# A float32 early up pass for the last frame block, and a float32 down pass for two blocks, in a PEER layer

**Trace summary.** One profiled execution on the slowest core, in us unless ns is written; L12 is line 12 of the kernel. 1 busy time (PEld: TensorE's weight loads), 2 busy tenths in 40 slices (PEclk: granted clock), 3 DMA queues, 4 the chain that ended last, 5 costly groups with the idle time before them and its releaser, 6 DMA issues.

```text
span 1734.2 us, 23540 instructions
## 1 busy us (share of the span) xinstructions
PE 1694.7 (98%) x7845; PEld 1396.2 (81%) x7845; DVE 1105.1 (64%) x2968; ACT 577.1 (33%) x929; POOL 927.0 (53%) x859
## 2 busy tenths in 40 slices
PE   7999999989999999999999999999999999999997
PEld 6877877778888878888888888888888888888886
DVE  4249968445788864444444444444688888888886
ACT  4333225343322322222222222223333333333333
POOL 3644400003354007777777777771777777777710
PEclk9999999999999999999999999999999999999999
DMA  5322231126667645444447544555999999999991
GB/s 162 105 61 58 65 65 55 42 73 219 214 236 255 218 134 145 146 145 145 145 144 244 146 146 146 146 146 165 385 390 376 370 375 361 373 375 362 378 331 49
DMA packets 182674, 351.04 MB, mean 202 GB/s; under 512 B 35600, under 2 KB 118928, under 8 KB 182448
## 3 DMA queue, kind: packets, MB, share of 16 engines
q1 hardware_dynamic: 147776, 282.74, 49.2%
q0 software_dynamic: 34816, 67.41, 10.8%
HBM read 289.04 MB, written 61.02 MB: 202 GB/s over the span
## 4 chain that ended last, share of the span: by engine, by line
PE 63%; DVE 0%; issue 0%; DVEq 0%; ACT 0%
PE psum L404 21%; PE psum L403 21%; PE psum L405 21%; DVE mixed L2095 0%; DVE mixed L2072 0%; DVEq L2019 0%; DVE rstd_final L815 0%; DVE rstd_final L821 0%; DVE rstd_final L817 0%; DVE rstd_final L819 0%; DVE rstd_final L813 0%; ACT rstd_final L2206 0%; DVE rstd_final L2081 0%; DVE rstd_final L2079 0%
## 5 line engine op out<-in xcount | busy, mean ns | idle before, releaser
L2281 POOL DMA_INDIRECT gate_map<-gate_total,gate_at x384 | 403.5, 1051 | 203.8 <-DVE same_expert L2026 113.2
L403 PE MATMUL psum<-x_hi,ts_hi_u 128*128 128x512 f32 x1024 | 399.1, 390 | 4.0 <-PEq L1641 2.3
L404 PE MATMUL psum<-x_lo,ts_hi_u 128*128 128x512 f32 x1024 | 398.4, 389 | 0.0
L405 PE MATMUL psum<-x_hi,ts_lo_u 128*128 128x512 f32 x1024 | 398.4, 389 | 0.0
L1529 DVE TENSOR_TENSOR ts_lo_u<-ts_raw_u,ts_hi_u 128x1024 fp32r<-128x1024 f32 x116 | 142.3, 1226 | 339.5 <-ACT ts_hi_u L1524 336.8
L403 PE MATMUL psum<-v_hi,c_hi 128*128 128x512 f32 x768 | 298.8, 389 | 0.0
L404 PE MATMUL psum<-v_lo,c_hi 128*128 128x512 f32 x768 | 298.8, 389 | 0.0
L405 PE MATMUL psum<-v_hi,c_lo 128*128 128x512 f32 x768 | 298.8, 389 | 0.0
L1560 ACT ACTIVATE ut_out_u<-psum 128x512 f32<-128x512 f32 x128 | 76.5, 598 | 494.1 <-PE psum L405 494.1
L2186 ACT ACTIVATE v_hi<-v_raw 128x1024 fp32r<-128x1024 f32 x128 | 135.8, 1061 | 312.4 <-PE psum L405 312.4
L2269 POOL DMA_INDIRECT sparse_rows<-in_peer_v,v_row x128 | 164.8, 1288 | 123.2 <-DVE sparse_more L2062 34.5
(11 more groups left out here) (251 smaller groups left out, 2307.5 us busy)
## 6 DMA issues: line engine op xcount, KB each, us to landing
ts_raw_u<-in_peer_u SPq DMA_DIRECT2D x128, 512.0 KB
v_raw<-in_peer_v SPq DMA_DIRECT2D x128, 512.0 KB, 6.1
gate_map<-zeros SPq DMA_DIRECT2D x32, 768.0 KB, 6.5
up_acts<-ut_out_u SPq DMA_DIRECT2D x128, 192.0 KB, 1.9
act_in<-up_acts SPq DMA_DIRECT2D x128, 192.0 KB, 6.3
gate_in<-gate_map SPq DMA_DIRECT2D x128, 192.0 KB, 6.8
raw_in<-in_w_in SPq DMA_DIRECT2D x56, 256.0 KB, 2.8
ts_raw_wq<-in_peer_wq SPq DMA_DIRECT2D x16, 512.0 KB, 6.6
```

What stands on the lines that cost most here:

```text
L403: nc.tensor.matmul(out, l_hi, r_hi, start=first, stop=False)
L404: nc.tensor.matmul(out, l_hi, r_lo, start=False, stop=False)
L405: return nc.tensor.matmul(out, l_lo, r_hi, start=False, stop=last)
L2281: nc.gpsimd.indirect_dma_start(gate_cells, bass.IndirectOffsetOnAxis(places["gate_at"][:, b, j:j + 1], 0), dn.total[:, b, j:j + 1], None). ...
```

**Timings so far.**

| what | value |
| --- | --- |
| median of 3 runs (range) | 1740.53 us (1738.93 to 1741.73) |
| the profiled execution, span | 1734.2 us |
| TensorE busy (granted clock 0.998) | 1694.7 us, 98% |
| VectorE / ScalarE / GpSimd busy | 1105.1 / 577.1 / 927.0 us |
| read / written in DRAM | 289.04 / 61.02 MB |

**Computes.**

```python
def peer(x, w_q, sub_keys, u_emb, v_emb):          # x: (512, 1024), u_emb and v_emb: (16384, 1024)
    q = jnp.einsum('nd,dhk->nhk', x, w_q)
    ...                                            # two top-16 lists for each of 8 heads, 128 keys each
    sc, sel = lax.top_k(cand, PEER_TOPK)
    eidx = jnp.take_along_axis(cidx, sel, axis=-1).reshape(N, PEER_HEADS * PEER_TOPK)   # 128 a frame
    gate = jax.nn.softmax(sc, axis=-1).reshape(N, PEER_HEADS * PEER_TOPK).astype(x.dtype)
    ...
    def block(args):                               # blocks of 128 frames
        xk, ek, gk = args
        a = jnp.einsum('nd,ned->ne', xk, u_emb[ek])
        coef = jax.nn.gelu(a, approximate=False) * gk
        return jnp.einsum('ne,ned->nd', coef, v_emb[ek])

def reference(...):
    h = h + token_mixer(rmsnorm(h, norm_mix[l]), w_in[l], w_uv[l], w_out[l])
    h = h + peer(rmsnorm(h, norm_ffn[l]), ...)
    h = rmsnorm(h, norm_final)
    return h[:, N_META:]
```

**Modification.**

- The last frame block (early) gets its up products for tiles 24 to 127 before the up loop: 26 groups of four tiles, 8 float32 matmuls of 512 columns each, without a split. That reads these tiles of `peer_u` (2 MB a group) a second time. The up loop then makes its 24 matmuls of a tile over 384 frames.
- Only two blocks stay dense. Each down tile has four float32 matmuls of 512 columns, without a split; v is loaded in pairs of tiles into a ring of 20, 12 of them before the up loop ends. Gates and activations share one map, read with one load of 256 KB a tile.
- Two blocks are summed by gathered rows: the early one from tile 6 of the up loop, one row a tile, its last 30 rows in the first 20 down tiles; the late one from down tile 26 to 124.
- The scatters fall from 384 to 256, 6 a group of the early pass and the rest in the first 94 tiles of the up loop.

```diff
-DENSE_BLOCKS = NB - 1
+DENSE_BLOCKS = NB - 2
+LATE_BLOCK, EARLY_BLOCK = NB - 2, NB - 1
 DENSE = DENSE_BLOCKS * P
 SLOTS = PEER_HEADS * PEER_TOPK
 ZERO_ROWS = 4
 WQ_RING = 3
 ZERO_STORES = P // ZERO_ROWS
+UP_FRAMES = FRAMES - P
+GROUP = 4
+GROUPS = (NKEYS - ROUTE_TILES) // GROUP
+EARLY_A = ROUTE_TILES * P * P
+EARLY_ROW = (NKEYS - ROUTE_TILES) * P
...
+        map_d = nc.dram_tensor("gate_act_map", (NKEYS, P, 2, DENSE), F32, kind="Internal").ap()
+        late_d = nc.dram_tensor("up_acts_late", (NKEYS, P, P), F32, kind="Internal").ap()
+        early_d = nc.dram_tensor("up_acts_early", (EARLY_A + P * EARLY_ROW, 1), F32, kind="Internal").ap()
...
+        w = FRAMES if n < ROUTE_TILES else UP_FRAMES
         act.wait_ge(self.product_done, n + 1)
         if n >= self.OUT:
             act.wait_ge(self.stored[i], 16 * (n // self.OUT))
-            act.wait_ge(self.sparse_stored[i], 16 * (n // self.OUT))
-        nc.scalar.activation(self.out[:, i], self.bank[n % 2], ACT.Gelu).then_inc(self.bank_read, 1)
-    def store(self, sp, acts_d, acts_s, n):
+            act.wait_ge(self.late_stored[i], 16 * (n // self.OUT))
+            act.wait_ge(self.early_stored[i], 16 * min(n // self.OUT, ROUTE_TILES // self.OUT))
+        nc.scalar.activation(self.out[:, i, 0:w], self.bank[n % 2][:, 0:w], ACT.Gelu).then_inc(self.bank_read, 1)
+    def store(self, sp, map_d, late_d, early_d, n):
         i = n % self.OUT
         sp.wait_ge(self.bank_read, n + 1)
-        sp.dma_start(acts_d[n], self.out[:, i, 0:DENSE]).then_inc(self.stored[i], 16)
-        sp.dma_start(acts_s[n], self.out[:, i, DENSE:FRAMES]).then_inc(self.sparse_stored[i], 16)
-def route(c, x_hi, x_lo, places, expert, gates, zeroed, wq, ut, nc, io, sem, sb, psum, ident, iota, gates_d, acts_d, acts_s, **_):
+        sp.dma_start(map_d[n, :, 1], self.out[:, i, 0:DENSE]).then_inc(self.stored[i], 16)
+        sp.dma_start(late_d[n], self.out[:, i, DENSE:UP_FRAMES]).then_inc(self.late_stored[i], 16)
+        if n < ROUTE_TILES:
+            by_tile = early_d[0:EARLY_A, :].rearrange("(t e f) o -> t e (f o)", t=ROUTE_TILES, e=P)
+            sp.dma_start(by_tile[n], self.out[:, i, UP_FRAMES:FRAMES]).then_inc(self.early_stored[i], 16)
...
+class EarlyTiles:
+    RING = 3
+    def __init__(self, c, sem, sb, psum, banks):
+        self.first = sb("early_tiles", [P, 2, GROUP, KT, P], c=c)
+        self.x = sb("early_x", [P, KT, P], c=c)
+        self.bank = [psum[:, b, :] for b in banks]
+        self.x_done = sem("early_x_done")
+        self.loaded = [sem(f"early_loaded{i}") for i in range(self.RING)]
+        self.product_done = sem("early_product")
+        self.bank_read = sem("early_bank_read")
+    def more_space(self, c, sb):
+        self.third = sb("early_tiles_third", [P, GROUP, KT, P], c=c)
+    def tiles(self, g):
+        return self.third[:] if g % self.RING == 2 else self.first[:, g % self.RING]
+    def load(self, sp, u, g):
+        t = ROUTE_TILES + g * GROUP
+        if g >= self.RING:
+            sp.wait_ge(self.product_done, g - self.RING + 1)
+        sp.dma_start(self.tiles(g), u[t:t + GROUP].rearrange("t p k e -> p t k e")).then_inc(self.loaded[g % self.RING], 16)
+    def product(self, nc, pe, g, done, first, use=0):
+        if first:
+            pe.wait_ge(self.x_done, 1)
+        else:
+            pe.wait_ge(self.bank_read, done - 1)
+        pe.wait_ge(self.loaded[g % self.RING], use * 16 + 16)
+        for k in range(KT):
+            last = nc.tensor.matmul(self.bank[g % 2], self.x[:, k], self.tiles(g)[:, :, k], start=k == 0, stop=k == KT - 1)
+        last.then_inc(self.product_done, 1)
...
+            sp.wait_ge(wq.product_done, SETS)
+            for g in range(2):
+                early.load(sp, io["peer_u"], g)
...
+            dve.wait_ge(wq.product_done, SETS)
+            nc.vector.tensor_tensor(early.x[:], x_hi[:, :, UP_FRAMES:FRAMES].bitcast(F32), x_lo[:, :, UP_FRAMES:FRAMES].bitcast(F32),
+                                    ALU.add).then_inc(early.x_done, 1)
...
+    LOW_V, HIGH_V = 12, 8
+    V_RING = LOW_V + HIGH_V
+    IN_RING = 6
+    COEFS = 4
...
+class SparseSum:
+    RING = 8
+    BODY = 8
+    def __init__(self, name, at, block, rows, more, c, sem, sb):
+        self.at, self.block, self.rows, self.more = at, block, rows, more
...
+    def gather_row(self, nc, pool, places, v_rows, j):
+        r = j % self.RING
+        if j >= self.RING:
+            pool.wait_ge(self.row_added, j - self.RING + 1)
+        nc.gpsimd.indirect_dma_start(
+            self.rows[:, r], None, v_rows,
+            bass.IndirectOffsetOnAxis(places["v_row"][:, self.at, j:j + 1], 0)).then_inc(self.row_in[r], 16)
+    def gather_act(self, nc, places, cells, j):
+        nc.gpsimd.indirect_dma_start(
+            self.picked[:, j:j + 1], None, cells,
+            bass.IndirectOffsetOnAxis(places["act_at"][:, self.at, j:j + 1], 0)).then_inc(self.picked_in[j // self.BODY % 2], 16)
+    def zero_more(self, nc, dve):
+        nc.vector.memset(self.more[:], 0.0).then_inc(self.more_zero, 1)
+        dve.wait_ge(self.more_zero, 1)
+    def weigh(self, nc, dve, gates, body):
+        cols = slice(body * self.BODY, (body + 1) * self.BODY)
+        dve.wait_ge(self.picked_in[body % 2], 16 * self.BODY * (body // 2 + 1))
+        nc.vector.tensor_tensor(self.weight[:, cols], self.picked[:, cols],
+                                gates[:, self.block].rearrange("p h k -> p (h k)")[:, cols], ALU.mult).then_inc(self.weighed, 1)
+        dve.wait_ge(self.weighed, body + 1)
+    def add_row(self, nc, dve, acc, gates, j):
+        if j % self.BODY == 0:
+            self.weigh(nc, dve, gates, j // self.BODY)
+        r = j % self.RING
+        into = acc[:, self.block] if j % 2 else self.more[:]
+        dve.wait_ge(self.row_in[r], 16 * (j // self.RING + 1))
+        if j >= 2:
+            dve.wait_ge(self.row_added, j - 1)
+        nc.vector.scalar_tensor_tensor(out=into, in0=self.rows[:, r], scalar=self.weight[:, j:j + 1], in1=into,
+                                       op0=ALU.mult, op1=ALU.add).then_inc(self.row_added, 1)
...
+    LAST = COEFS
+    late, soon = sums
+    FIRST_ADD = 6
+    UP_ADDS = TILES - FIRST_ADD
+    PER_GROUP = 6
+    LEAD = 1
+    LEFT_BY = 20
+    FIRST_LATE = 26
+    SCATTERS = DENSE_BLOCKS * SLOTS
...
+    def early_by(n):
+        return max(0, n - FIRST_ADD)
+    def scattered_by(n):
+        left = SCATTERS - GROUPS * PER_GROUP
+        return GROUPS * PER_GROUP + min(left, -(-n * left // (TILES - 10)))
+    def early_left_by(e):
+        return UP_ADDS + min(SLOTS - UP_ADDS, e * (SLOTS - UP_ADDS) // LEFT_BY)
+    def late_by(e):
+        return min(SLOTS, max(0, e - FIRST_LATE) * SLOTS // (NKEYS - FIRST_LATE - LAST))
...
             def product(e):
-                i, use = e % RAW, e // RAW + 1
-                dve.wait_ge(act_in[i], 16 * use)
-                dve.wait_ge(gate_in[i], 16 * use)
-                if e >= 2:
-                    dve.wait_ge(c_lo_done, e - 1)
-                nc.vector.tensor_tensor(dn.coef[:, e % 2], dn.act_in[:, i], dn.gate_in[:, i], ALU.mult).then_inc(coef_done, 1)
-            def low(e):
-                i = e % RING
-                dve.wait_ge(v_hi_done, e + 1)
-                nc.vector.tensor_tensor(dn.v_lo[:, i], dn.v_raw[:, e % RAW], dn.v_hi[:, i].bitcast(F32), ALU.subtract).then_inc(v_lo_done, 1)
-                dve.wait_ge(c_hi_done, e + 1)
-                nc.vector.tensor_tensor(dn.c_lo[:, i], dn.coef[:, e % 2], dn.c_hi[:, i].bitcast(F32), ALU.subtract).then_inc(c_lo_done, 1)
...
+                i = e % IN_RING
+                dve.wait_ge(map_in[i], 16 * (e // IN_RING + 1))
+                if e >= COEFS:
+                    dve.wait_ge(down_done, e - COEFS + 1)
+                nc.vector.tensor_tensor(dn.coef[:, e % COEFS], dn.map_in[:, i, 0], dn.map_in[:, i, 1], ALU.mult).then_inc(coef_done, 1)
...
             ut.split_lo(nc.vector, dve, R + 1)
+            soon.zero_more(nc, dve)
+            for m in range(SCATTERS):
+                total_gate(m, *place(m))
             for n in range(TILES):
                 if n + 2 < TILES:
                     ut.split_lo(nc.vector, dve, n + (R + 2))
-                for m in range(n * PER_TILE, min((n + 1) * PER_TILE, DENSE_BLOCKS * SLOTS)):
-                    total_gate(m, *place(m))
-            for e in range(EARLY):
+                for j in range(early_by(n), early_by(n + 1)):
+                    soon.add_row(nc, dve, acc, gates, j)
+            for e in range(COEFS):
                 product(e)
-                low(e)
-            dve.wait_ge(ut.product_done, NKEYS)
-            nc.vector.memset(dn.more[:], 0.0).then_inc(more_zero, 1)
-            dve.wait_ge(more_zero, 1)
-            for e in range(EARLY, NKEYS):
-                product(e)
-                low(e)
-                for j in range(rows_by(e), rows_by(e + 1)):
-                    if j % BODY == 0:
-                        weigh(j // BODY)
-                    add_row(j)
```

(175 more changed lines are left out.)

234 lines of the change are left out of this document (100 added, 134 removed).

**Outcome.** Slower: a run takes 2.3% more time than it did.

The changed kernel takes 1779.0 us (1774.8 to 1785.7), the kernel before 1740.9 us in the same runs: a ratio of 1.0226, 95% interval 1.0203 to 1.0249, 38 us slower. The profiled execution has a span of 1778.1 us.

A forecast was written before the change was run, and what follows sets the result against it. TensorE was taken to bound the kernel in the up and down loops. Savings of 135 and 60 us against 187 us added gave 8 us less; with 4 us of waits, it forecast 1736 us, range 1713 to 1768.

The forecast's parts named there:

- TensorE's own work: Matmul time on TensorE: 135 us off the up loop, 187 us added early, 60 us off the down loop; 8 us less.
- the float32 term: Early pass and down loop: a float32 matmul of 512 columns takes 0.90 us, so 187 us more and 60 us less.
- I expect 4 us of waits: Supply of data, mainly in the down loop: larger packets and the ring of 20 v tiles help, leaving 4 us.
- the slack of six tiles: Up loop: it should just cover GpSimd's two gathers and a scatter in an up tile of 4.1 us.
- The bytes: Down loop: about 176 MB to move in some 450 us, 390 GB/s, against 373 to 389 before; supply may take the gain back.
- The strongest rival: DMA at 373 GB/s, down loop 472 us, GpSimd delaying up-loop rows some 15 us: about 1765 us; chance of slower 0.36.

**Why the prediction was wrong.**

The prediction was 1736 us, range 1713 to 1768: 8 us less of TensorE's own work and 4 us of new waits. The changed kernel took 1779.0 us.

**The main cause.** The kernel is 38 us slower because GpSimd's queue holds TensorE back in the up and the down loop. Where it had 640 indirect DMAs, it now has 768 (256 scatters of gates, 256 gathers of rows, 256 gathers of activations), in a stretch in which TensorE has only 1046 us of work. They need 1.43 us each, 1097 us, and go out from 644 to 1740 us with hardly a pause but the 0.3 us between two. VectorE waits for the rows that come late, and TensorE for VectorE. With the 256 activation gathers left out the kernel took 1737.2 us instead of 1779.0; with 52 scatters moved from the early pass (the up products of the last frame block, ahead of the up loop) into the up loop it took 1826.7 us. Behind it stands a second limit, the bytes of the down loop, which still costs 25 us when GpSimd is relieved: without the activation gathers, cutting the gathered rows to a quarter brought 1737.2 down to 1712.6 us.

**TensorE's own work: right in its mechanism, the float32 term mis-sized.** The prediction took 135 us off the up loop for 384 columns instead of 512; 226 against 172 ns for 2,496 matmuls is 134 us. It priced a float32 matmul of 512 columns at 0.90 us, from a stretch of shorter ones; it measured 0.855 us. So the early pass adds 178 us and not 187, the down loop saves 83 us and not 60, and the gain is about 40 us and not 8. That a gain of nearly this size is in the change is shown: without the activation gathers, with the gathered rows cut to a quarter and with the loads of v spread over ten tiles, the kernel took 1703.8 us, 35 us under the kernel before.

**"I expect 4 us of waits": the step that failed.** The waits and what followed them cost about 78 us. Within it, the sentence that two gathers and a scatter in an up tile of 4.1 us leave GpSimd "almost nothing, and the slack of six tiles should just cover that" was the wrong one. It compared durations without the 0.3 us gap, which it named and did not add (with it, its own figures make 1.04 + 2 x 1.35 + 3 x 0.3 = 4.6 us, more than the tile), and it looked at one tile of the loop and not at the whole row. With the gap, six scatters take 205.9 / 156 x 6 = 7.9 us, more than the 6.8 us of an early group, so GpSimd is 29 us late when the up loop is under way, then has 24 gathers to make before its first regular tile, and never has a pause in which to catch up. The whole row would have told it: by the prediction's own figures and the gap, 256 scatters of 1.34 us and 512 gathers of 1.65 us are 1188 us, against the 187 + 429 + 461 = 1077 us of work that it gave TensorE. Measured, they are 1097 against 1046 us.

**The bytes: the right suspicion, at a wrong size.** The prediction asked for 176 MB in the down loop, 390 GB/s, and doubted that DMA could go past 373 to 389. It went to 398 to 400 with all gathers and to 408 without the activation gathers. But since float32 was faster than assumed, the loop would want 176 MB in 438 us, 402 GB/s, which is just at that ceiling. It does cost time: in the kernel without the activation gathers the down loop took 469 us, and 449 us when the gathered rows were cut to a quarter as well.

**The strongest rival named both limits and underpriced one.** It gave 1765 us: 472 us and the last tiles for the down loop, by the bytes, and 15 us of lateness in the up loop. From its start to the end the down loop took 486 us, and the up loop 42 us more than its own work. The range ended at 1768, eleven under the measured time, because GpSimd was treated there as a surcharge on one loop.

**What a local wait is worth.** The trace of the changed kernel shows a hole at 858 us, VectorE waiting 13.5 us for the first activations, and one near 1063 us, where 6 MB of v are loaded at once and hold up the tiles of u. It is tempting to add them up. With the late start cured by moving 52 scatters behind it the kernel took 1826.7 us, which prices the two together and not the start alone. With the burst spread over ten tiles TensorE made 252 matmuls instead of 208 in the 50 us of the hole, and the kernel took 1787.2 us. The same spreading took 8.7 us off, from 1712.6 to 1703.8, in the kernel whose GpSimd had time over. Why the other came out slower was not found out: its profiled execution is 5 us longer, and its last gather 4 us later.

**What to carry to other kernels.**

When work is moved to rows gathered one by one, count the issues of the whole stretch, multiply by the time from one start to the next (here 1.27 to 1.47 us, not the 0.95 us of the shortest duration), and set that against the new, shorter time of the engine that was the limit. A speed-up of TensorE shortens the time in which the other queues must do the same work, so every queue that had some room before has to be priced anew, GpSimd's and the bytes alike. Two limits of nearly the same height hide each other: test them in a square of four kernels, and do not count on the width of a hole in the trace while another queue sets the pace without a pause.

**What the runs showed of the hardware.**

**An indirect DMA costs GpSimd about the same, from 512 bytes to 512 KB.** Row gathers of 512 KB, of 128 KB and activation gathers of 512 bytes all have a shortest duration of 0.93 to 0.95 us and the gap of 0.3 us; with quarter rows the mean from one start to the next fell only from 1.43 to 1.40 us. The Trainium skill, "Perfetto Trace Analysis", section "DMA Instruction — SWDGE (GPSIMD)", says that the profile ends such an instruction when the descriptors are generated and not when the data has moved. The trace agrees: durations near 1 us, and 10.1 us as the median from issue to landing of the rows.

**The issues grow longer beside a busy VectorE.** The groups of GpSimd in the changed kernel, first from 720 to 800 us, where VectorE does nothing, then from 1400 to 1600 us, where it is busy for more than half of the time:

```profile
L2409 POOL DMA_INDIRECT gate_act_map<-gate_total,gate_at x63 | 60.4, 958 | 20.0 <-issue 17.0 <-DMA gate_act_map<-gate_total,gate_at 2.7 <-PE psum L1623 0.3
...
L2070 POOL DMA_INDIRECT late_rows<-in_peer_v,v_row x68 | 80.5, 1184 | 22.5 <-issue 20.1 <-DVE mixed L2098 2.1 <-DVE late_more L2098 0.3
L2075 POOL DMA_INDIRECT late_act<-up_acts_late,act_at x68 | 77.4, 1138 | 20.7 <-issue 20.7
```

That is 80 / 63 = 1.27 us an issue against 200 / 136 = 1.47 us. The first are scatters and the others gathers, but gathers show it too: nine of them between 855 and 865 us, where VectorE stands still, take 0.94 or 0.95 us each. The timeline near 1505 us has single issues of 1.84 us beside VectorE's sums and 0.94 us between them; not every issue beside a sum is long, those at 866 to 869 us take 0.93 to 0.95 us. The Trainium skill, "Advanced Engine Details and Errata", section "GPSIMD Details", states that GpSimd shares a read and a write interface with VectorE, with conflicts for instructions of two SBUF inputs; the row sums are such instructions, and the longer issues agree with it. No run took VectorE's sums away, so the link is argued and not shown; the bytes alone do not explain it: with quarter rows the mean of a late row gather is 1.10 us (1.20 with full rows), that of an early one 1.17 us (1.10).

**DMA went higher than before.** 408 GB/s over 300 us, with loads of 1 MB and 256 KB beside the row gathers, where the kernel before had 373 to 389. The Trainium skill, "DMA: Bandwidth & Descriptors", section "Specifications", gives about 358 GB/s as the limit of HBM for a core, which it reckons as the 716 GB/s of a stack divided by two cores, and 435 as that of the fabric; the measured rate, with the kernel on one core, lies above the first, a share of two, and below the second.

**A wait costs more than its length.** Four windows of the changed kernel around the hole in the up loop:

```profile
855.00:860.00 5.00, 3.11 (x18) 2.79 (x17) 0.00 (x0) 1.86 (x3) 3.78 (x5) 1.00 1.04 411
860.00:865.00 5.00, 0.00 (x0) 0.00 (x0) 0.00 (x0) 0.00 (x0) 3.78 (x5) 0.51 0.31 103
865.00:870.00 5.00, 1.24 (x4) 1.25 (x5) 3.98 (x5) 0.00 (x0) 3.78 (x5) 0.50 0.60 193
870.00:875.00 5.00, 5.00 (x21) 5.00 (x20) 2.20 (x2) 0.00 (x0) 4.08 (x4) 0.63 0.88 330
```

While TensorE stood still, the granted clock fell from 1.00 to 0.50, from 2.4 to 1.2 GHz, and in the first window in which TensorE was busy again it made 21 matmuls in 5 us instead of 29.
